# Queries of all tiles ahead of the chunks, sample states inside the chunks of a hybrid layer

## The diff under test

The queries of all nine tiles are computed in a stage ahead of the chunks, the samples' tile first, into one qT for all tiles. The samples' attention and the samples' gate stand in that stage. In each chunk two sample states are handled: ScalarE casts a state to bf16 and masks B, TensorE multiplies the state with the four C columns of its own sample (instead of a masked C of 64 columns), GpSimd scales the state, VectorE adds. The transposed result is copied and transposed back once at the end. In the front, six tiles are normed ahead of the first step instead of four, and two exponentials move to the start. Memory places, rings of PSUM banks and waits are laid out anew; the masked C and B tensors and the input selbd are gone.

```diff
-    RD, RS, RV, RL = (0, 1), (2, 3), (4, 5), (6, 7)
+    RQ, RZ, RY, RS, RV, RL = (0, 1, 2, 3), (0,), (1,), (2, 3), (4, 5), (6, 7)
+    UNITS = [(i, h) for i in (8, 0, 1, 2, 3, 4, 5, 6, 7) for h in range(2)]
...
     def pe_front():
-        for t in range(4):
+        for t in range(6):
             pe_norm('in', t, FR)
...
+    def pe_qstage():
+        for u, (i, h) in enumerate(UNITS):
+            pe_q(i, h, 0)
+            pe_q(i, h, 1)
+            if u >= 2:
+                pe_qtr(*UNITS[u - 2])
+            if u == 6:
+                pe_swa_scores()
+            if u == 9:
+                pe_swa_values()
+            if u == 14:
+                pe_swa_tr()
+        pe_qtr(*UNITS[16])
+        pe_qtr(*UNITS[17])
+        pe_z(8, 0, 0)
+        pe_z(8, 0, 1)
+        pe_decr()
+        pe_z(8, 1, 0)
+        pe_z(8, 1, 1)
+        pe.wait_ge(*at('act.z', 1, 8))
+        pe_atr(8, TS)
+
+    def pe_yo8(s):
+        pe.wait_ge(*at('act.sm', 'h0T', s))
+        if s == 0:
+            pe_bank(RY, ('yoT',), ('act.sm', 'yoT'))
+        o = bank(B.of[('yoT',)])
+        for j in range(8):
+            m = pe.matmul(o[:, j * 64 + 4 * s:j * 64 + 4 * s + 4], lhsT=h0T[s % 2][:, j * 128:(j + 1) * 128],
+                          rhs=CT[:, j // 4, HALF + 4 * s:HALF + 4 * s + 4], start=True, stop=True)
+        m.then_inc(*sig('pe.sm', 'yoT', s))
+
+    def pe_sst(s, g):
+        pe.wait_ge(*at('act.sm', 'bms', s))
+        if s == 0:
+            pe.wait_ge(*at('dve.xw', 'o', 8))
+        b = pe_bank(RL, ('sst', s, g), ('dve.sm', 'hn', s, g))
+        pe.matmul(bank(b), lhsT=bms[s % 2][:, g * 128:(g + 1) * 128], rhs=xw8[:, g * 512:(g + 1) * 512], start=True,
+                  stop=True).then_inc(*sig('pe.sm', 'sst', s, g))
...
     def pe_chunks():
         for c in range(8):
             pe_scores(c, 0)
             pe_seg(c, 0, 128, Um)
             pe_seg(c, 1, 128, Um)
-            pe_q(c + 1, 0, 0)
+            pe_z(c, 0, 0)
             if c >= 1:
                 pe_atr(c - 1, 128)
             pe_cb(c, 128)
             pe_su(c, 0)
             pe_scores(c, 1)
-            pe_q(c + 1, 0, 1)
+            pe_z(c, 0, 1)
             pe_su(c, 1)
             pe_yoff(c, 0)
             pe_pv(c, 0)
-            pe_q(c + 1, 1, 0)
+            pe_yo8(2 * c)
+            pe_sst(2 * c, 0)
             pe_yoff(c, 1)
             pe_seg(c, 2, 128, Um)
             pe_scores(c, 2)
             pe_pv(c, 1)
-            pe_q(c + 1, 1, 1)
+            pe_z(c, 1, 0)
             pe_seg(c, 3, 128, Um)
-            pe_qtr(c + 1, 0)
+            pe_sst(2 * c, 1)
+            pe_z(c, 1, 1)
             pe_scores(c, 3)
-            pe_z(c, 0, 0)
             pe_pv(c, 2)
+            pe_yo8(2 * c + 1)
+            pe_sst(2 * c + 1, 0)
             pe_ydiag(c, 128, 0)
-            pe_z(c, 0, 1)
+            pe_sst(2 * c + 1, 1)
             pe_ydiag(c, 128, 1)
             if c >= 1:
                 pe_ytr(c - 1, 128)
-            pe_qtr(c + 1, 1)
-            pe_z(c, 1, 0)
             pe_pv(c, 3)
-            pe_z(c, 1, 1)
...
-        for s in range(NSB):
-            pe.wait_ge(*at('act.sm', 'h0T', s))
-            for g in range(2):
-                m = pe.matmul(bank(yb[g])[0:TS], lhsT=CTm[:, s, g, :], rhs=h0T[s % 2][:, g * 512:(g + 1) * 512],
-                              start=(s == 0), stop=(s == NSB - 1))
...
 # ScalarE, a chunk
-            if c >= 1:
-                act_z(c - 1, 0)
-                act_z(c - 1, 1)
             act_scores(c, 0)
...
-            act_qc(c + 1, 0)
...
+            act_z(c, 0)
+            act_z(c, 1)
             act_scores(c, 3)
             act_ov(c, 2)
+            if c < 7:
+                act_h0(2 * c + 2)
             if c >= 1:
                 act_mx(c - 1, 128)
             act_ov(c, 3)
+            if c < 7:
+                act_h0(2 * c + 3)
...
 # VectorE, a chunk
             dve_yoe(c, 128, 0)
+            dve_hn(2 * c, 0)
             dve_yoe(c, 128, 1)
             dve_att(c, 0)
-            dve_rope_q(c + 1, 0)
             dve_att(c, 1)
             dve_dcm(c, 128, 1)
-            dve_xw('o', c + 1)
+            dve_hn(2 * c, 1)
             if c >= 1:
                 dve_ymix(c - 1, 128)
-            dve_rope_q(c + 1, 1)
-            dve_qT(c + 1, 0)
+            dve_hn(2 * c + 1, 0)
             dve_att(c, 2)
             dve_yd(c, 128, 0)
+            dve_hn(2 * c + 1, 1)
+            if c < 7:
+                dve_xw('o', c + 1)
             dve_yd(c, 128, 1)
-            dve_qT(c + 1, 1)
...
 # GpSimd
+    def pool_hm(s):
+        h = h0f[s % NH]
+        pool.wait_ge(*at('act.sm', 'h0T', s))
+        if s == 0:
+            pool.wait_ge(*at('act.sm', 'decr'))
+        ptt(heads(h, 16), heads(h, 16), bc(decr[:, s, :].unsqueeze(2), [128, 16, 64]), ALU.mult, 'pool.hm', s)
...
             pool_rcs(c + 1)
+            if c < 7:
+                pool_hm(2 * c + 2)
...
             pool_ya(c)
+            if c < 7:
+                pool_hm(2 * c + 3)
...
 # the states' loads start earlier
-        sp.wait_ge(*at('pe.z', 1, 8))
+        sp.wait_ge(*at('pe.q', 0, 7))
         for s in range(NH):
             sp.dma_start(out=h0f[s], in_=sssm[s]).then_inc(*sig('h0f%d' % s, s, by=16))
```

More of the change, by code:

```diff
@@ L286, in build @@
     wq = [Place(nc, a, a + 16384).put("wq_%d" % i, [128, NK, 512], BF16) for i, a in enumerate((XP_AT, W_AT))]
[L289 to L303, removed]
-    ov = S2.ring("ov", 2, [128, 4, 65], F32)
[L305 to L321, removed]
+    cbm = X.put("cbm", [128, 2, 128], F32)
+    kvo = Place(nc, T_AT - 2048, T_AT).put("kvo", [128, 4, 128], F32)
+    zs8 = Place(nc, T_AT - 2048, T_AT).put("zs8", [TS, 1024], BF16)
+    S2 = Place(nc, XP_END, T_AT - 2048)
+    qT = S2.put("qT", [128, 8, HALF], BF16)
+    ov = S2.ring("ov", 2, [128, 4, 65], F32)
+    xw8 = S2.put("xw8", [TS, 1024], BF16)
+    S4 = Place(nc, DK_AT, XP_AT)
+    att = S4.put("att", [128, 1024], BF16)
+    S1_AT = S4.top
     kcT = S4.put("kcT", [128, NSB, 128], BF16)
@@ L326, in build @@
     qTs = S4.put("qTs", [128, NSB, 8, 4], BF16)
+    vs_al = S4.put("vs_al", [TS, 2, 64], BF16)
+    on_sb = S4.put("on_sb", [64, 1024], F32)
+    dn_sb = S4.put("dn_sb", [64, 1024], F32)
     dtm = S4.put("dtm", [TS, 16, 16], F32)
[L328 to L334, removed]
+    qT8 = S4.put("qT8", [128, 8, TS], BF16)
+    qbf = S4.ring("qbf", 2, [128, 512], BF16)
+    rtmp = S4.put("rtmp", [128, 4, 64], F32)
+    S1 = Place(nc, S1_AT, XP_AT)
+    ymix = S1.put("ymix", [128, 1024], BF16)
+    Pp = S1.ring("Pp", 2, [128, 4, 128], BF16)
+    yA = S1.ring("yA", 2, [128, 1024], F32)
+    rhs_cs = S1.put("rhs_cs", [128, 16, 128], F32)
+    yB = S1.put("yB", [128, 1024], F32)
+    dcy = S1.put("dcy", [128, 16, 128], BF16)
+    Po = S1.ring("Po", 2, [128, 4, 128], BF16)
+    h0f = Place(nc, XP_AT, XP_END).ring("h0f", 4, [128, 1024], F32)
+    NH = len(h0f)
+    S3 = Place(nc, W_AT, W_AT + 16384)
+    xdt = S3.ring("xdt", 2, [128, 1024], BF16)
+    xw = S3.put("xw", [128, 1024], BF16)
+    HB_AT = S3.top
+    hbf = S3.put("hbf", [128, 1024], BF16)
+    yoTs = Place(nc, HB_AT, HB_AT + 2048).put("yoTs", [128, 512], F32)
+    zs = S3.put("zs", [128, 1024], BF16)
+    h0T = S3.ring("h0T", 2, [128, 1024], BF16)
+    bms = S3.ring("bms", 2, [TS, 256], BF16)
+    decr = S3.put("decr", [128, 16, 16], F32)
     R_AT = T_AT - 9 * D * 4
     resid = Place(nc, R_AT, T_AT).put("resid", [128, 9, D], F32)
-    wblk = [Place(nc, W_AT + 16384 * i, W_AT + 32768).put("wblk_%d" % i, [128, NK, 512], BF16) for i in range(2)]
+    wblk = [Place(nc, W_AT + 16384 * (1 - i), W_AT + 32768).put("wblk_%d" % i, [128, NK, 512], BF16) for i in range(2)]
     wblk.append(Place(nc, W2_AT, W2_AT + 16384).put("wblk_2", [128, NK, 512], BF16))
@@ L366, in build @@
     F_END = Place(nc, W_AT, W_AT + 32768)
-    F = Place(nc, W_AT, W_AT + 32768)
-    wgu = [F.put("w%s_%d" % (nm, i), [128, NK, 256], BF16) for i in range(2) for nm in ("g", "u")]
+    F = (Place(nc, W_AT + 16384, W_AT + 32768), Place(nc, W_AT, W_AT + 16384))
+    wgu = [F[i].put("w%s_%d" % (nm, i), [128, NK, 256], BF16) for i in range(2) for nm in ("g", "u")]
     wg, wu = wgu[0::2], wgu[1::2]
@@ L708, in pe_atr, with pe_decr @@
         m.then_inc(*sig('pe.swa', 'atr', j))
-    def pe_chunks():
[L711 to L715, removed]
+    def pe_decr():
+        pe.wait_ge(*at('dve.sm', 'dtm'))
+        b = pe_bank(RL, ('decr',), ('act.sm', 'decr'))
+        pe.matmul(bank(b)[:, 0:256].rearrange("p (b h) -> p b h", b=16), lhsT=onesf[0:TS], rhs=dtm, start=True,
+                  stop=True).then_inc(*sig('pe.sm', 'decr'))
+    def pe_qstage():
[35 more added lines that the diff above has]
+                  stop=True).then_inc(*sig('pe.sm', 'sst', s, g))
+    def pe_chunks():
         pe.wait_ge(*at('dve.kv', 'kT', 8))
@@ L747, in pe_chunks, with pe_sample_y @@
                 pe_ytr(c - 1, 128)
-            pe_qtr(c + 1, 1)
-            pe_z(c, 1, 0)
             pe_pv(c, 3)
-            pe_z(c, 1, 1)
```

(139 more changed lines are left out.)

211 lines of the change are left out of this document (72 added, 139 removed).

## What the kernel has to compute

```python
def mixer(h, pos, ssm0, conv0, kbuf, vbuf, lp):
    proj = h @ lp['w_in']
    z, xbc, dt_raw, q, k, v = jnp.split(proj, [s1, s2, s3, s4, s5], axis=-1)
    xbc, conv_new = causal_conv(xbc, conv0, lp['conv_w'], lp['conv_b'])
    xs, bm, cm = jnp.split(xbc, ...)
    dt = jax.nn.softplus(dt_raw + lp['dt_bias'])
    y, ssm_new = ssd_scan(xs, dt, a, bm, cm, ssm0)        # chunks of 128 tokens, state carried on
    y = y + xs * lp['d_skip']
    g = y * jax.nn.silu(z)
    y = rmsnorm(g, lp['gate_norm'])
    q, k = rope(q, pos), rope(k, pos)
    att = swa_banded(q, k, v, sinks) if kbuf is None else swa_cached(q, kcat, vcat, pos, k_pos, sinks)
    return concatenate([y, att]) @ lp['w_out'], ssm_new, conv_new, k_new, v_new

def layer(x, ...):
    x = x + mixer(rmsnorm(x), ...)
    x = x + cross_attn(rmsnorm(x), mk, mv, lp)
    return x + ffn(rmsnorm(x), lp)
```

## The kernel as it stood

| | before |
|---|---|
| timed runs, us | 2096.56, 2293.64, 2309.94 |
| profiled execution, us | 2097.88 |
| its span in the profile (slowest core, core 1), us | 2096.8 |
| spans of the cores, us | 2070.2 to 2096.8 |
| busy share PE, DVE, ACT, POOL | 86%, 40%, 29%, 15% |
| mean granted clock of core 1 | 0.931 |
| first query matmul (L616) | 337.3 us |
| first matmul of the samples' states (L775) | 634.2 us |
| output projection in the chain of waits | 735.03 us |

### One profiled run, no edit

The page is one execution under the profiler, slowest core; times in us unless marked ns, Lnnn a source line. Parts: engine busy times, 40 slices in busy tenths (PEclk is TensorE's granted clock), DMA queues, the critical chain, the costliest instruction groups (busy, mean ns, idle before and its releaser), DMA issues.

```text
span 2096.8 us, 33149 instructions; the slowest of 8 cores (2070.2 to 2096.8 us)
## 1 busy us (share of the span) xinstructions
PE 1808.1 (86%) x12380; PEld 1008.8 (48%) x12380; DVE 830.0 (40%) x1481; ACT 612.3 (29%) x918; POOL 319.0 (15%) x538
## 2 busy tenths in 40 slices
PE   2588898889874399895599999999999989999997
PEld 1244453434430144452344486446844764585464
DVE  1466765877756512507511132112301321141127
ACT  3798553555552200722910000000000000000004
POOL 0100113433320000022111001110201022011100
PEclk9799999999895599997899999999999999999999
DMA  9361255000068276559243336441643264145434
GB/s 236 71 141 48 47 82 89 1 1 1 1 99 270 74 150 124 124 86 151 42 70 60 56 51 106 74 73 26 92 80 61 38 105 68 34 62 103 79 81 170
DMA packets 72554, 174.41 MB, mean 83 GB/s; under 512 B 10544, under 2 KB 19504, under 8 KB 68784
## 3 DMA queue, kind: packets, MB, share of 16 engines
q0 software_dynamic: 55616, 111.24, 33.8%
q1 hardware_dynamic: 15776, 60.40, 8.8%
q10 hardware_dynamic: 1008, 0.67, 0.1%
HBM read 264.10 MB, written 21.42 MB: 136 GB/s over the span
## 4 chain that ended last, share of the span: by engine, by line
PE 66%; DMA 9%; DVE 8%; ACT 8%; issue 7%; POOL 1%; DVEq 0%; ACTq 0%; SPq 0%; POOLq 0%
PE ps L471 54%; DMA wu<-w_up 3%; PE ps L616 3%; ACT xn L1012 2%; PE ps L628 2%; DMA h0f<-sssm 2%; DVE cacc L1479 2%; PE ps L987 1%; DMA xine<-xpv 1%; PE ps L643 1%; DMA s_ssm<-h0f 1%; ACT L1015 1%; DMA wblk<-cmk 1%; ACT cacc L1043 1%; DVE rden L1825 1%
## 5 line engine op out<-in xcount | busy, mean ns | idle before, releaser
L471 PE MATMUL ps<-mixT,wg 128*128 128x512 bf16 (+1 forms) x2112 | 351.5, 320 | 14.1 <-DMA wu<-w_up 12.6
L471 PE MATMUL ps<-mixT,wu 128*128 128x512 bf16 (+1 forms) x2112 | 346.0, 317 | 0.0
L1372 ACT ACTIVATE sg<-ps 128x512 f32<-128x512 f32 x132 | 62.4, 473 | 894.7 <-PE ps L471 891.0
L471 PE MATMUL ps<-wd,aT 128*128 128x256 bf16 (+1 forms) x2736 | 306.7, 273 | 4.3 <-DVE aT L1409 3.7
L1409 DVE TENSOR_TENSOR aT<-sg,ps 128x512 bf16<-128x512 f32 x132 | 70.0, 532 | 584.2 <-PE ps L471 583.7
L471 PEld LDWEIGHTS ps<-wd,aT 128*128 128x128 bf16 (+1 forms) x2736 | 265.8, 99 | 44.5 <-issue 17.8
L471 PEld LDWEIGHTS ps<-mixT,wg 128*128 128x128 bf16 x2112 | 162.6, 99 | 185.7 <-issue 23.1
L1409 DVE TENSOR_TENSOR resid<-resid,ps 128x256 f32<-128x256 f32 (+1 forms) x378 | 170.1, 457 | 197.9 <-PE ps L471 193.3
L471 PEld LDWEIGHTS ps<-mixT,wu 128*128 128x128 bf16 x2112 | 161.3, 98 | 166.1
L471 PE MATMUL ps<-wblk,mixT 128*128 128x512 bf16 (+1 forms) x576 | 128.4, 384 | 1.1 <-ACT mixT L1221 1.1
L1479 DVE SCALAR_TENSOR_TENSOR cacc<-cbuf,cw,cacc 128x512 f32<-128x512 f32 x132 | 99.1, 751 | 74.1 <-ACT cacc L1043 64.3
(11 more groups left out here) (294 smaller groups left out, 2021.8 us busy)
## 6 DMA issues: line engine op xcount, KB each, us to landing
wg<-w_gate POOLq DMA_DIRECT2D x88, 256.0 KB, 7.9
wu<-w_up POOLq DMA_DIRECT2D x88, 256.0 KB, 11.4
wd<-w_down POOLq DMA_DIRECT2D x50, 320.0 KB, 5.5
xin<-xo SPq DMA_DIRECT2D x8, 1024.0 KB, 6.1
wblk<-w_out POOLq DMA_DIRECT2D x16, 512.0 KB, 15.3
h0f<-sssm SPq DMA_DIRECT2D x16, 512.0 KB, 6.5
s_ssm<-h0f SPq DMA_DIRECT2D x16, 512.0 KB, 4.6
xin<-xo SPq DMA_DIRECT2D x32, 256.0 KB, 9.2
```

What stands on the lines that cost most here:

```text
L471: i = pe.matmul(out, lhsT=lhs[k], rhs=rhs[k], start=(k == 0), stop=(k == n - 1))
L1372: act.activation(out=sg[k % 2][:, 0:gsz], in_=bank(B.of[('fg', n, c2, gi)])[:, 0:gsz], func=AF.Silu).then_inc(*sig('act.sg', n, c2, gi))
```

## A guess before measuring

The prediction took VectorE and the chain between engines to bound the chunk at 28.5 us. Query stage +79, chunks -37 and sample stage -97 summed to -55 us: 2042 us, range 2008 to 2078.

## On the chip

Run time went up by 0.88%.

The changed kernel took 2110.8 us (median of five; 2105.38 to 2122.43), the kernel before 2096.56 us (median of five). The ratio is 1.0088, with a 95% interval of 1.0055 to 1.0121: slower by 0.9%, where 55 us less were forecast. Two of the five executions before, 2293.64 and 2309.94 us, ran in a slower state and are left out of the ratio, which rests on the three from 2091.58 to 2096.56 us.

A forecast was written before the change was run, and what follows sets the result against it.

The forecast's parts named there:

- the norming of two more tiles ahead: Front of the kernel: norming six tiles ahead of the first step was put at zero, give or take 5 us.
- the 28.5: Chunks: estimated length of one chunk, bound by VectorE and the chain between engines; 8 x 4.6 = 37 us less.
- the 25 us of VectorE's work: Chunks: VectorE loses the rotation and copies, gains four additions of 0.687 us, and stays near 25 us.
- the 5 us of work that left TensorE: Each chunk: query matmuls (7 us) and transposes (1 us) leave, about 3 us of small matmuls come; about 23 us remain.
- the strongest way to the other side: Chunks: GpSimd's two new products hold VectorE up by 4.7 us, freed TensorE time is not recovered; chunk 37.8 us, total 2116.
- The rival's condition: Chunks: GpSimd's new products hold VectorE up, each costing it as much again as it lasts, 4.7 us for both.
- the forecast's rival: Whole kernel with chunks of 37.8 us because GpSimd holds VectorE up: 2097 + 79 + 37 - 97 = 2116 us.
- The samples' stage: Between chunks and output projection: shrinks from 124.7 us to the last rows' chain, about 28 us; 97 us less.
- The query stage: Ahead of the chunks: query matmuls and samples' gate blocks 70 us, plus an estimated 17 us, 87 us; 79 us more.
- the 8 that were subtracted: Before the change: 8 us between the first query matmul and the chunks, set against the new stage's 87 us.
- the gate's own matmuls: Stage ahead of the chunks: the samples' gate blocks, 32 matmuls, take 7.04 us back to back.

## Looking back

### Why the prediction was wrong

The main cause of the measured 0.9% is at the very start, in two lines that the forecast did not price. The change moves two exponentials of per-head constants ahead of the first norm, and with them ScalarE's wait for all broadcast constants. The last of these, the 512 KB of the gate norm, lands 37.7 us after its issue, so ScalarE begins at 41.9 us instead of 13.9, and the first query matmul comes 20.5 us later. With the two exponentials alone put back, the kernel took 2093.64 us, a ratio of 1.0008 (0.9978 to 1.0037) to before instead of 1.0088. Without that wait the change is neither faster nor slower. The forecast had put only the norming of two more tiles ahead at zero, give or take 5 us, and that is what it was worth; of the exponentials it said nothing.

Most of the 55 us that were forecast was lost in the chunks, and that is the step that failed: "VectorE and the chain between engines now bound the chunk, at 28.5 us by my estimate". The chunk took 35.2 us, longer than the 33.1 us of before, which is 8 x 6.7 = 54 us against the forecast. No row stood behind the 28.5. It lies between the 25 us of VectorE's work and the old period, and nearly at the old period less the 5 us of work that left TensorE (8 us out, 3 in): in effect it counted the removed work as time saved, and the chain between the engines, which it named, was not added up.

- TensorE's work was not what the chunk lasted. When 32 matmuls with unused results, 7 us at the full clock, were put into each chunk, the period rose by 0.7 us, from 35.2 to 35.9 (1.1 us on the average core), and the eight chunks with what follows them by 14 us, for 55 us of work. Up to 1.1 us a chunk may have been hidden by fewer meetings of VectorE and GpSimd in that run. TensorE is idle about 9 us of each chunk and runs a good part of the rest at the lower clock: the granted clock over the chunks fell from 0.92 to 0.79, so TensorE was still busy 212 us in the eight chunks, against 230 before, although 256 matmuls of 512 columns had left them. The clock's two levels are seen in one chunk: the same eight matmuls of z take 3.51 us soon behind a wait of 1.98 us, at a granted clock of 0.53, and 1.89 us later, at 1.00. (The Trainium skill, "TensorE: Matmul & The Clock Gate", section "What's actually happening", gives the two levels, 1.2 and 2.4 GHz, as idle and busy; the trace agrees.)
- GpSimd's products hold VectorE up. The forecast named this as the strongest way to the other side, but gave it no share of the 28.5 us. With GpSimd's products of 14 sample states left out the period fell from 35.2 to 32.1 us, and the attention product `att` from 1.49 to 0.75 us. With all work of those samples left out it fell to 32.2 us, no further. So the samples cost the chunk 3 us (2.9 on the average core, 2.6 of them through GpSimd), nearly all of it through GpSimd's products. The rival's condition was right, its size (37.8 us) too large: VectorE lost 2.4 us of busy time a chunk ((157.4 - 142.7) / 6), not 4.7.
- The silu of z moved into the middle of the chunk. Its second half was given a place in the ring of two PSUM banks of the scores, so the last scores wait 3.05 us until ScalarE has done two squares, a square root, two loads of its tables and the silu. With that half in another ring the period fell by 2.1 us (1.6 on the average core) and the kernel by 7 us. The forecast did not look at which reader frees which bank.
- Both together (all samples' work out, silu's bank moved) gave 31.0 us, so the two causes overlap by about 1 us. TensorE then waits for VectorE and ScalarE instead. What makes the last 2.5 us to the forecast stays open; the fixed order of VectorE's and ScalarE's programs and the lower clock are candidates, and no run divides them.

That the 2110.8 us measured lie near the 2116 us of the forecast's rival is luck. The rival had 37 us more in the chunks, where 16 were measured, and nothing at the start, where 20 were.

The terms that held. The samples' stage shrank from 124.7 to 24.0 us; 28 us were forecast. The query stage took 101.0 us up to the first chunk against 87 forecast, a term that was too small by 14 us, 10 of which count, since the stage before was 12.4 us and not the 8 that were subtracted. Two groups around the samples' attention ran partly at the lower clock (one block of 16 matmuls took 6.0 us instead of 3.6), TensorE waited 2.3 us for the samples' cached values, whose transfer took 28.5 us, and 1.8 us for an exponential of ScalarE. From the last transposed query to the first chunk's scores it took 13 us, 7.3 of them the gate's own matmuls, which the forecast had; most of the rest is waits of 1.5 and 2.9 us for ScalarE, which does two silus, an exponential, two casts of states and three table loads in a row there. The six tiles normed ahead were put at zero, and are zero: on core 0 the first query matmul comes at 335.1 us with six tiles and at 335.4 us with four.

### What to carry to other kernels

When dense matmuls are taken out of a stage that several engines hand round in turn, price the stage that stays by its chain of waits, not by what leaves TensorE: 32 more matmuls a chunk, 7 us of work, cost about 1 us. Look in the diff for what each small moved line waits on (a shared semaphore for several broadcasts held ScalarE for 28 us) and for which reader frees each PSUM bank, and count a GpSimd operation on SBUF operands as time of VectorE as well wherever VectorE has a product of two SBUF operands to do. When a single edit shortens a chain, see whether it also moved other operations onto or off each other: two edits worth 3.0 and 2.1 us alone were worth 4.2 together.

### What the runs showed of the hardware

A broadcast of 512 KB of gate norm to 128 partitions, issued at 4.14 us, while the core moved 10.9 MB in its first 60 us, landed only at 41.8 us; in the kernel before the same broadcast took 36.2 us. A VectorE product of 0.43 us from SBUF took 2.06 us beside a GpSimd product of 1.90 us, while an addition with one operand in PSUM stayed at 0.68 us beside four GpSimd products that took 5.51 us. And 256 extra matmuls (55 us at 0.216 us each) lengthened TensorE's busy time in the eight chunks by 40.4 us only (252.1 for 211.7), while the granted clock rose from 0.79 to 0.87, and took another 30 us out of its idle time (39.9 for 70.0).
